# Seven staging buffers in the first stage, and the constants loaded behind a later token tile

**Trace summary.** How to read it: one execution, slowest core, us unless ns; L and a number is a source line. 1 busy time by engine, 2 the same in 40 slices (tenths; PEclk the granted TensorE clock), 3 DMA queues, 4 the chain that set the end, 5 groups by cost and what they waited for, 6 DMA issues and landing times.

```text
span 2263.8 us, 51127 instructions; the slowest of 8 cores (2249.7 to 2263.8 us)
## 1 busy us (share of the span) xinstructions
PE 2169.8 (96%) x18188; PEld 1520.9 (67%) x18188; DVE 639.1 (28%) x1365; ACT 792.0 (35%) x2269; POOL 438.4 (19%) x603
## 2 busy tenths in 40 slices
PE   5799999999999999999799999999999999999998
PEld 4566766667667777778644788886666666655564
DVE  4641111111112444444524300033322212211114
ACT  4425555555554434343612355550000000001111
POOL 1013323223232111110110011142332322310000
PEclk9899999999999999999989999999999999999999
DMA  9843444435445564647984443436644545427454
GB/s 231 219 79 56 89 76 86 77 51 93 75 80 89 86 118 72 116 79 128 151 192 168 113 72 66 76 57 99 100 78 65 92 80 91 75 52 138 104 119 158
DMA packets 107390, 228.95 MB, mean 101 GB/s; under 512 B 16784, under 2 KB 42000, under 8 KB 101392
## 3 DMA queue, kind: packets, MB, share of 16 engines
q0 software_dynamic: 63936, 142.63, 40.0%
q1 hardware_dynamic: 40176, 80.66, 11.5%
q10 hardware_dynamic: 3040, 2.39, 0.3%
HBM read 331.48 MB, written 36.77 MB: 163 GB/s over the span
## 4 chain that ended last, share of the span: by engine, by line
PE 90%; DMA 3%; ACT 3%; issue 2%; DVE 1%; ACTq 0%; POOL 0%; DVEq 0%; SPq 0%; POOLq 0%
PE bank L1844 21%; PE bank L782 15%; PE bank L769 13%; PE bank L1780 10%; PE bank L2084 10%; PE bank L1553 5%; PE bank L1033 1%; DMA arena<-xall 1%; PE bank L1114 1%; PE bank L1153 1%; PE bank L1121 1%; PE bank L1304 1%; PE bank L1224 1%; PE bank L1119 1%; DMA o_sv<-arena 1%
## 5 line engine op out<-in xcount | busy, mean ns | idle before, releaser
L1844 PE MATMUL bank<-arena 128*128 128x368 bf16 (+1 forms) x3072 | 477.6, 317 | 0.0
L782 PE MATMUL bank<-arena 128*128 128x256 bf16 (+1 forms) x3584 | 420.6, 275 | 20.1 <-ACT arena L883 8.2
L1844 PEld LDWEIGHTS bank<-arena 128*128 128x128 bf16 x3072 | 297.9, 98 | 169.3
L782 PEld LDWEIGHTS bank<-arena 128*128 128x128 bf16 x3584 | 348.5, 98 | 78.0 <-issue 23.4
L769 PE MATMUL bank<-arena 128*128 128x368 bf16 (+3 forms) x1792 | 307.5, 326 | 1.5 <-DVE arena L838 1.5
L769 PEld LDWEIGHTS bank<-arena 128*128 128x128 bf16 x1792 | 163.8, 98 | 121.3 <-issue 3.1
L1780 PE MATMUL bank<-arena 128*128 128x256 bf16 x2048 | 227.8, 274 | 0.0
L2084 PE MATMUL bank<-arena 128*128 128x448 bf16 (+2 forms) x1280 | 222.5, 337 | 0.0
L1780 PEld LDWEIGHTS bank<-arena 128*128 128x128 bf16 x2048 | 200.3, 98 | 25.5 <-issue 0.4
L460 POOL DMA_DIRECT2D arena<-w_in x192 | 104.9, 563 | 545.2 <-PE bank L1777 296.5
L1890 ACT ACTIVATE arena<-bank 128x368 bf16<-128x368 f32 (+1 forms) x96 | 38.5, 473 | 439.9 <-PE bank L1844 439.9
(11 more groups left out here) (195 smaller groups left out, 2159.6 us busy)
## 6 DMA issues: line engine op xcount, KB each, us to landing
arena<-w_in POOLq DMA_DIRECT2D x320, 256.0 KB, 8.7
arena<-xall SPq DMA_DIRECT2D x24, 1024.0 KB, 9.9
arena<-w_out POOLq DMA_DIRECT2D x12, 896.0 KB, 16.4
arena<-csk POOLq DMA_DIRECT2D x16, 512.0 KB, 5.8
arena<-csv POOLq DMA_DIRECT2D x16, 512.0 KB, 5.5
arena<-cfk POOLq DMA_DIRECT2D x16, 512.0 KB, 7.1
arena<-cfv POOLq DMA_DIRECT2D x16, 512.0 KB, 9.4
arena<-w_out POOLq DMA_DIRECT2D x8, 1024.0 KB, 16.0
```

The costliest lines, as they stand in the source:

```text
L782: ins = pe.matmul(out=bk[0:rows, 0:264 if n == 1 else 256], lhsT=hT[:, c, t0:t0 + rows], rhs=w[:, c, :], start=(c == 0), stop=(c == 15))
L1844: ins = pe.matmul(out=o, lhsT=slab[:, k, wc], rhs=h1T[:, k, t0:t1], start=(k == 0), stop=(k == 15))
```

**Timings so far.**

| | us |
|---|---|
| time before, median of 3 runs (2262.09 to 2264.25) | 2263.07 |
| profiled execution, its own time | 2265.41 |
| span of its slowest core (core 7); the others 2249.7 to 2258.9 | 2263.8 |
| TensorE matmul busy | 2169.8 (96%) |
| mean granted TensorE clock, the eight cores | 0.987 to 0.99 |
| largest wait of ScalarE for a store of the first stage | 8.24 |

**Computes.**

```python
def rmsnorm(x, g):
    x32 = x.astype(jnp.float32)
    y = x32 * lax.rsqrt(jnp.mean(x32 * x32, axis=-1, keepdims=True) + RMS_EPS)
    return (y * g.astype(jnp.float32)).astype(x.dtype)
...
    p = jnp.einsum('bsd,dn->bsn', h, w_in0)     # D_MODEL 2048, 8 heads of 128 for each mixer
    ...
    f_logit = p[..., o:o + FOX_HEADS].astype(jnp.float32) + b_forget.astype(jnp.float32)
    logf = jax.nn.log_sigmoid(f_logit)
    fq, fk, fv = (_heads(t, FOX_HEADS) for t in parts[0:3])
    sq, sk, sv = (_heads(t, SB_HEADS) for t in parts[4:7])
...
            fo = fox_prompt(fq, fk, fv, logf_p)
            so = sb_prompt(sq, sk, sv)
            mix = jnp.concatenate([fo * jax.nn.silu(fz), so * jax.nn.silu(sz)], axis=-1)
            hp = hp + jnp.einsum('bsn,nd->bsd', mix, w_out0)
            fox_k_prompt, fox_v_prompt, fox_logf_prompt = fk, fv, logf_p
            sb_k_prompt, sb_v_prompt = sk, sv
```

**Change tried.** In the first stage the 18 stored tiles take seven staging buffers in turn instead of three. Four of them lie where the cached keys of the first stream are loaded later; that load now waits until the last store from each of these four has landed. The load of the constants, of the layer-norm weights and of the cached forget logs is issued at step 12 of the stage instead of 7, behind the load of token tile 15 and ahead of that of tile 16 (counted from 0, in the order of the stage). VectorE converts the constants at step 16 instead of 12.

```diff
-STG_BUF = [n_ % 3 if n_ < 18 else (n_ - 18) % 7 for n_ in range(len(OUT_TILES))]
+STG_BUF = [n_ % 7 if n_ < 18 else (n_ - 18) % 7 for n_ in range(len(OUT_TILES))]
...
         kv_off = rC.top
+        first_stg = stg[0:3] + [view_at(kc0_off + 1024 * k, [128, 256], F32) for k in range(4)]
...
-            if p == 7:
+            if p == 12:
                 sp.dma_start(out=cst_f[:, 1:NCST, :], in_=cst[:, 128:].rearrange("p (a b) -> p a b", a=NCST - 1)).then_inc(s_cst2, 16)
                 sp.dma_start(out=lngbT, in_=lngb).then_inc(s_lnw, 16)
                 for b in range(4):
...
-            if p == 12:
+            if p == 16:
                 dve.wait_ge(s_cst2, 16)
                 dve.tensor_copy(out=cst_b[:, 1:NBC, :], in_=cst_f[:, 1:NBC, :])
                 dve.tensor_copy(out=cst_h, in_=cst_f[:, NBC:NBC + NHC, :])
...
-                    act.activation(out=stg[STG_BUF[n]][0:rows, :], in_=bk[0:rows, 0:256], func=AF.Copy).then_inc(s_ea, 1)
+                    act.activation(out=stage_buf(n)[0:rows, :], in_=bk[0:rows, 0:256], func=AF.Copy).then_inc(s_ea, 1)
...
+        def stage_buf(n):
+
+            return (first_stg if n < 18 else stg)[STG_BUF[n]]
...
-            eng.dma_start(out=dst[:, h0 * 128:h0 * 128 + 256], in_=stg[STG_BUF[n]][0:rows, :]).then_inc(s_stg[STG_BUF[n]], 16)
+            eng.dma_start(out=dst[:, h0 * 128:h0 * 128 + 256], in_=stage_buf(n)[0:rows, :]).then_inc(s_stg[STG_BUF[n]], 16)
...
             m, h0 = GROUPS[g]
+            if j == 0:
+                for k in range(3, 7):
+                    pool.wait_ge(s_stg[k], 16 * STG_BUF[0:18].count(k))
             if j == 1:
```

More of the change, by code:

```diff
@@ L878, in act_tile @@
                     for h in range(2):
-                        ins = act.activation(out=stg[STG_BUF[n]][0:64, 128 * h:128 * h + 128], in_=bk[64 * h:64 * h + 64, 0:128],
+                        ins = act.activation(out=stage_buf(n)[0:64, 128 * h:128 * h + 128], in_=bk[64 * h:64 * h + 64, 0:128],
                                              func=AF.Copy)
```

**Effect.** The kernel needs nearly the same time, 0.33% less.

| | before | after |
|---|---|---|
| time, median of 20 runs, us | 2264.32 | 2255.75 |
| ratio of the times | | 0.9967, 95% interval 0.9956 to 0.9977 |
| single executions, lowest, us | 2262.09 | 2251.89 |
| span of the slowest core in the profiled execution, us | 2263.8 (core 7) | 2265.3 (core 4) |
| span of core 7 in it, us | 2263.8 | 2245.7 |

The change makes the kernel faster by a third of a per cent, about half of what was forecast. By that count the time after is 2255.3 us (19 executions, 2251.9 to 2269.1) against 2264.2, 8.9 us less.

A forecast was written before the change was run, and what follows sets the result against it. The prediction took TensorE to set the pace, held up by ScalarE's waits for stores. From 2263.1 us it took 17.3 for waits and clock and added 2 for token tiles: 2248 us, between 2242 and 2257.

The forecast's parts named there:

- The four pauses of the core that was slowest before, 15.5 us, and 1.8 for the clock, vanish: Between 60 and 95 us, TensorE's waits for ScalarE before projection tiles, 15.5 us, and 1.8 us of lowered clock should go.
- That gain is the kernel's: The waits removed in the first stage, 17.3 us at most, were taken off the kernel's time of 2263.1 us.
- Seven buffers are enough, as a store has some 15 us: In the first stage, a tile waits for the store seven tiles back, about 15 us, so all store waits should go.
- Token tiles asked for faster cost 2 us: Token tiles land 10.1 us after issue, with four buffers; that holds narrowly, and 2 us was charged for waits.
- A delay of 6 us of the last tile is hidden by 12 us of slack: Constants now ahead of the last token tile delay it 6 us, hidden as its scaled copy is wanted some 12 us later.
- The gain reaches the end: TensorE sets the pace behind this stage too and releases the next windows' loads, so up to 17.3 us should reach the end.
- The other side, a last tile 19.1 us late and 2270 us: Transfers limit, store waits become token-tile waits, last tile 19.1 us late against 12 of slack: 2270 us; slower given 0.03.

**Why the prediction was right or wrong.**

The forecast was 2248 us, 15.3 us less than before; the time fell by 8.9. The direction and the source of the gain were right, the size was about double.

**Main cause.** With seven buffers TensorE hardly stands any more before its projections until ScalarE, held up by its stores, has read a bank: summed over those pauses in one profiled execution each, the eight cores lost 3.5 to 16.6 us before, 10.7 in the mean, and 0.3 to 4.8 after, 2.2 in the mean. The difference of 8.5 us comes close to the 8.9. Moving the loads was needed for it, as the seven buffers alone, with the loads where they had been, gave 4 us (2260.0). Of the 6.4 us that are missing against the forecast, 2.8 go to the last token tile, which now came late: with the constants, the layer-norm weights and the forget logs all issued behind it instead of ahead of it, the kernel took 2252.5 us against the 2255.3 of the change as made. SyncE could then issue the tile at 82 to 89 us; in the change as made it did so only at 98 to 101, since the small loads of forget logs ahead of the tile, with the constants in front of them, held SyncE for 16.7 to 23.0 us. The other 3.7 us come, as the traces have it but no run shows by itself, from a sum that was read from the one core with the most to gain.

- *The four pauses of the core that was slowest before, 15.5 us, and 1.8 for the clock, vanish.* Right for that core, core 7: its first stage ended 16.4 us earlier, at 127.8 instead of 144.2 us, and its span fell by 18.1, from 2263.8 to 2245.7. The prediction saw ScalarE wait once for a store; it waited a second time about as long, before the copy that ended the longest of the four pauses:

```profile
91.48 0.38 ACT L883 ACTIVATE arena<-bank 128x256 f32<-128x256 f32 x1 [8.06 <-DMA o_sv<-arena]
```

- *That gain is the kernel's.* This step failed, and about 3.7 us of the shortfall are its share (15.3 forecast, 11.6 measured where the last tile is on time). The sum was read from the core that had the most to gain in that execution; core 1 had 3.5 us of such pauses and core 5 had 5.6. The time is that of whichever core is slowest then. With the tile on time, cores 0 and 3 ended the stage at 129.0 and 130.2 us where core 7 ended it at 124.1. Nor is core 7 a slow core in itself: in 14 other executions of the kernel before it was the slowest in one. Over them the mean core took 2258.3 us and the slowest one 5.2 more; in ten executions of the change beside them it was 2249.3 and 6.2. So the mean core gained 9.0 us, and 10.6 with the tile on time (2257.4 to 2246.8, on another chip), not 15.
- *Seven buffers are enough, as a store has some 15 us.* Off in size on some cores. After the change, ScalarE on core 6 still waited 5.00 and 2.16 us for stores:

```profile
75.39 0.38 ACT L884 ACTIVATE arena<-bank 128x256 f32<-128x256 f32 x1 [5.00 <-DMA o_sv<-arena]
...
82.10 0.56 ACT L880 ACTIVATE arena<-bank 64x128 f32<-64x128 f32 x2 [2.16 <-DMA o_sv<-arena]
```

- *Token tiles asked for faster cost 2 us.* No such wait was seen for the tiles ahead of the last; the waits stood in another place, at the last one.
- *A delay of 6 us of the last tile is hidden by 12 us of slack.* This step failed too, in the size of the delay. On core 7 the squares of the last tile began at 106.7 us with the loads ahead of it and at 89.2 with them behind, 17.5 us apart, not 6. The prediction gave no working for the 6; all that it reckoned with was the time the constants take to land. But the four small loads block the engine that issues them: without the constants in front of them they held SyncE for 7.4 to 9.4 us, with the constants for twice that. The slack was not too small. With the loads behind, TensorE came to the tile at 109.2 us on this core, 20.0 after its squares had begun, and the way from the squares to the scaled copy takes some 4.3 of them (106.7 to 111.0 us, where TensorE waited for it); the remaining 15.7 fell short of 17.5 by about what TensorE waited, 1.31. Against the old schedule the tile wasn't late at all, with squares at 106.7 instead of 109.3 us; but TensorE, which had come to it at 129.4 us, now came some 20 us sooner.
- *The gain reaches the end.* Nearly. From the end of the first stage to the end of the program the mean core took 2117.9 us before and 2119.8 after. About 1.1 of these 1.9 us is one wait in the first window: TensorE waits for ScalarE's weights of the attention 2.0 us in the mean, 0.9 before, as ScalarE stands longer (4.0 to 6.6 us, 3.6 to 4.9 before) until a small store has landed. Why that store is slower was not tried. Both means are of one execution each; the other runs with seven buffers had 2118.7 to 2121.1.
- *The other side, a last tile 19.1 us late and 2270 us.* It was given as the way to a slower kernel, and it does occur, on a single core in single executions: core 4's wait of 17.08 us and a time of 2266.9. What it stood for there was not the constants' landing but the logs' issue and a slow landing of the tile, 21.2 us against 8.8 on core 7.

The Trainium skill, Perfetto Trace Analysis, section What "DMA-bound" means, counts the issuing engine's sequencer among the things that can bound a kernel, and reads a queue track that is solid with issues as descriptor generation and not data movement. The trace agrees with the first: SyncE's row of 22.97 us for four loads of 32 KB is such a track. It does not bear out the second, as the same four loads took 7.4 to 9.4 us without the constants in front of them, and the first of the four took 0.66 us even with them.

**What to carry to other kernels.**

When a wait is taken away from a queue's consumer, read the queue itself as well: what stands in it behind the old wait, and how long its issuing engine is held by each entry. Small scattered loads belong behind the last load that anyone waits for, and a load moved later must be checked against the schedule as it will be, not the old one. In a program on several cores, work out the gain for each core, and from more than one execution; the core that was slowest in one profile had the most to gain in it, 16.6 us of pauses against a mean of 10.7 here.

**What the runs showed of the hardware.**

- Four loads of 32 KB each held the issuing engine for 16.7 to 23.0 us in the changed kernel, with 1,344 KB of constants ahead of them in its queue (12.30 on one core when it was run again), and for 7.4 to 9.4 us with the constants issued behind them; a token tile of 1,024 KB stood ahead of them either way. Such a tile took 0.33 us to issue where the logs came behind it, and 0.53 to 6.56 us right behind them. The Trainium skill, DMA: Bandwidth & Descriptors, section Rules for kernel authors, says that transfers under 64 KB pay mostly overhead. The trace agrees: with the constants behind them the logs took 5.1 to 8.6 us each to land on core 0, and the constants, 42 times the bytes, 16.4.
- The same tile load took 8.8 us to land on core 7 and 21.2 on core 4 in one execution, with 2.8 us between their issues. In 100 to 108 us SyncE's queue had moved 1.05 MB on core 7 and 0.01 on core 4, GpSimd's 0.68 and 1.24. The cores run the same program, and which of them is late changes with each execution.
- Two parts of a change can each be worth little, 4 and 1 us here, and 9 together, because each alone leaves the wait that the other hides.
